# Starting the second SSD group, the convolution taps and the layer norm earlier in a hybrid decoder layer

## The edit

SSD steps 4 to 7 move two units ahead, so that the gap between the two groups is gone. The layer norm's tasks move three to two units ahead and the pointwise products one. The two halves of ln_apply become one task, whose operations on the four tiles are interleaved on VectorE and ScalarE. The pair of taps that VectorE did at the first half of each tile from unit 62 on is now done from unit 54 on.

```diff
     for s in range(8):
-        at = 54 + 2 * s + 2 * (s // NT)
-        put(at, "ssd_a", s)
-        put(at + 2, "ssd_b", s)
-
-    for u in range(56, 72, 2):
+        put(54 + 2 * s, "ssd_a", s)
+        put(56 + 2 * s, "ssd_b", s)
+
+    for u in range(56, 70, 2):
         h[u].sort(reverse=True)
-    put(68, "ln_sum")
-    put(70, "ln_mean")
-    put(72, "ln_square")
-    put(74, "ln_var")
-    put(75, "ln_apply", 0)
-    put(76, "ln_apply", 1)
+    put(65, "ln_sum")
+    put(67, "ln_mean")
+    put(69, "ln_square")
+    put(71, "ln_var")
+    put(73, "ln_apply")
     for f in range(4):
-        put(78 + f, "pw", f)
+        put(77 + f, "pw", f)
...
-                        one, two = 2 * args[0], 2 * args[0] + 1
-                        ln_tanh_of(one)
-                        ln_tanh_of(two)
-                        pw_hi_of(one)
-                        pw_hi_of(two)
+                        ln_tanh_of(0)
+                        ln_tanh_of(1)
+                        pw_hi_of(0)
+                        ln_tanh_of(2)
+                        pw_hi_of(1)
+                        ln_tanh_of(3)
+                        pw_hi_of(2)
+                        pw_hi_of(3)
...
-                    if name == "in" and args[1] == 0 and 2 * args[0] >= 62:
+                    if name == "in" and args[1] == 0 and 2 * args[0] >= 54:
                         convolve(2)
...
-                        one, two = 2 * args[0], 2 * args[0] + 1
-                        ln_scale(one)
-                        ln_scale(two)
-                        ln_affine(one)
-                        ln_affine(two)
-                        ln_silu(one)
-                        ln_silu(two)
-                        pw_lo_of(one)
-                        pw_lo_of(two)
+                        ln_scale(0)
+                        ln_scale(1)
+                        ln_affine(0)
+                        ln_scale(2)
+                        ln_affine(1)
+                        ln_silu(0)
+                        ln_scale(3)
+                        ln_affine(2)
+                        ln_silu(1)
+                        pw_lo_of(0)
+                        ln_affine(3)
+                        ln_silu(2)
+                        pw_lo_of(1)
+                        ln_silu(3)
+                        pw_lo_of(2)
+                        pw_lo_of(3)
```

More of the change, by code:

```diff
@@ L1339, in _ @@
                     elif name == "ln_apply":
-                        if args[0] == 0:
-                            dve.wait_ge(conv_r.sem, conv_r.at(layer, 1))
-                            ts(None, par("lng", 0, 8), par("lng", 0, 8), 0.5, ALU.mult)
+                        dve.wait_ge(conv_r.sem, conv_r.at(layer, 1))
+                        ts(None, par("lng", 0, 8), par("lng", 0, 8), 0.5, ALU.mult)
                         def ln_scale(i):
```

## The program it belongs to

```python
def conformer_conv_mixer(u, w_dw, b_dw, ln_g, ln_b, w_pw):
    a, g = u[..., :CONV_WIDTH], u[..., CONV_WIDTH:]
    h = a * jax.nn.sigmoid(g)
    h = causal_depthwise_conv(h, w_dw, b_dw)
    h = jax.nn.silu(layer_norm(h, ln_g, ln_b))
    return h @ w_pw

def ssd_mixer(z, xbc, dt_raw, conv_w, conv_b, dt_bias, a_log, d_skip, norm_g):
    bsz, s, _ = z.shape
    xbc = jax.nn.silu(causal_depthwise_conv(xbc, conv_w, conv_b))
...
    y = ssd_chunked(xs, dt, a_neg, bm, cm)
    y = y + d_skip.astype(jnp.float32)[:, None] * xs.astype(jnp.float32)
    y = y.reshape(bsz, s, SSD_WIDTH).astype(z.dtype)
    return rms_norm(y * jax.nn.silu(z), norm_g)

def hybrid_layer(x, ...):
    h = rms_norm(x, norm_g)
    u = h @ w_in
...
    o_mla = mla_mixer(...) * jax.nn.silu(g_mla)
    o_conv = conformer_conv_mixer(u_conv, ...) * jax.nn.silu(g_conv)
    o_ssd = ssd_mixer(z, xbc, dt_raw, ...)
    y = jnp.concatenate([o_mla, o_conv, o_ssd], axis=-1) @ w_out
    return x + y
```

## Where the time went without the edit

| what | value |
|---|---|
| median of 3 runs | 1583.46 us (1583.12 to 1583.54) |
| the profiled execution's own time | 1583.54 us |
| its span in the trace | 1581.7 us |
| TensorE busy | 1543.9 us (98%) |
| VectorE busy | 1009.4 us (64%) |
| ScalarE busy | 690.7 us (44%) |
| granted TensorE clock, mean | 0.995 |
| TensorE's longest wait, on VectorE's low parts of the weights | 10.1 us |
| TensorE's waits on VectorE at the first ssd_a, both layers | 4.6 us |
| TensorE not busy between 580 and 600 us (19.68 of 20.00 us busy) | 0.3 us |

### Profiler output for the unedited kernel

The page is one execution under the profiler, slowest core; times in us unless marked ns, Lnnn a source line. Parts: engine busy times, 40 slices in busy tenths (PEclk is TensorE's granted clock), DMA queues, the critical chain, the costliest instruction groups (busy, mean ns, idle before and its releaser), DMA issues.

```text
span 1581.7 us, 18434 instructions
## 1 busy us (share of the span) xinstructions
PE 1543.9 (98%) x7062; PEld 1229.3 (78%) x7062; DVE 1009.4 (64%) x1496; ACT 690.7 (44%) x1014; POOL 44.6 (3%) x86
## 2 busy tenths in 40 slices
PE   7999999999999999999999999999999999999997
PEld 6777777777788887788887877777777887878885
DVE  7544674889988877443454456658898978762321
ACT  7455543334356645222254455433444565452110
POOL 0000000000000000110000000000000000001100
PEclk9999999999999999999999999999999999999999
DMA  5322232122233233544432222222212232235441
GB/s 221 93 90 81 94 91 70 67 67 67 72 111 108 85 93 96 166 143 145 140 100 83 86 81 97 76 67 74 73 67 87 93 121 101 78 107 162 147 136 64
DMA packets 44423, 158.13 MB, mean 100 GB/s; under 512 B 5520, under 2 KB 5808, under 8 KB 44336
## 3 DMA queue, kind: packets, MB, share of 16 engines
q1 hardware_dynamic: 36720, 129.64, 25.3%
q0 software_dynamic: 6464, 23.12, 5.1%
q10 hardware_dynamic: 1152, 4.19, 0.7%
HBM read 148.50 MB, written 8.44 MB: 99 GB/s over the span
## 4 chain that ended last, share of the span: by engine, by line
PE 83%; DVE 9%; ACT 5%; issue 1%; DMA 1%; ACTq 0%; DVEq 0%; POOL 0%; POOLq 0%
PE acc L493 18%; PE acc L495 18%; PE acc L494 18%; PE S L498 6%; PE S L493 3%; PE S L495 3%; PE S L494 3%; PE T L495 3%; PE T L493 3%; PE T L494 3%; DVE wlo L1010 2%; PE O L498 2%; ACT L733 1%; PE T L632 1%; DVE hlo L1093 1%
## 5 line engine op out<-in xcount | busy, mean ns | idle before, releaser
L493 PE MATMUL acc<-hhi,whi 128*128 128x512 f32 (+1 forms) x1504 | 601.8, 400 | 14.1 <-DVE wlo L1010 13.5
L1010 DVE TENSOR_TENSOR wlo<-stage,whi 128x1024 fp32r<-128x1024 f32 (+2 forms) x252 | 300.8, 1197 | 453.9 <-ACT whi L745 451.6
L495 PE MATMUL acc<-hhi,wlo 128*128 128x512 f32 (+1 forms) x1504 | 588.8, 392 | 0.0
L494 PE MATMUL acc<-hlo,whi 128*128 128x512 f32 (+1 forms) x1504 | 588.5, 391 | 0.0
L745 ACT ACTIVATE whi<-stage 128x1024 fp32r<-128x1024 f32 (+2 forms) x252 | 260.1, 1036 | 446.3 <-PE acc L495 227.8
L493 PEld LDWEIGHTS acc<-hhi,whi 128*128 128x128 f32 (+1 forms) x1504 | 282.7, 188 | 78.8 <-DVE wlo L1010 15.1
L495 PEld LDWEIGHTS acc<-hhi,wlo 128*128 128x128 f32 (+1 forms) x1504 | 282.4, 188 | 62.1
L494 PEld LDWEIGHTS acc<-hlo,whi 128*128 128x128 f32 (+1 forms) x1504 | 282.9, 188 | 60.2 <-issue 2.9
L1065 DVE SCALAR_TENSOR_TENSOR cacc<-glu,pv,cacc 128x512 f32<-128x512 f32 x240 | 171.7, 749 | 4.7
L733 ACT ACT_TABLE_LOAD x67 | 86.0, 1283 | 7.4 <-issue 5.1
L733 ACT ACTIVATE prob<-S,cols 128x128 f32<-128x128 f32 (+3 forms) x48 | 25.3, 528 | 117.7 <-DVE cols L1269 117.7
(11 more groups left out here) (229 smaller groups left out, 1557.7 us busy)
## 6 DMA issues: line engine op xcount, KB each, us to landing
stage<-weights SPq DMA_DIRECT2D x236, 512.0 KB, 3.4
y_features<-xg POOLq DMA_DIRECT2D x32, 256.0 KB, 4.1
acsb<-acs_rows POOLq DMA_DIRECT2D x16, 384.0 KB, 4.1
xg<-x_features ACTq DMA_DIRECT2D x8, 512.0 KB, 9.5
xr<-x_features POOLq DMA_DIRECT2D x16, 256.0 KB, 4.2
xr<-y_features POOLq DMA_DIRECT2D x16, 256.0 KB, 4.1
stage<-weights SPq DMA_DIRECT2D x8, 256.0 KB, 2.6
stage<-weights SPq DMA_DIRECT2D x4, 384.0 KB, 3.0
```

The lines of the kernel that those rows point to most:

```text
L493: nc.tensor.matmul(out, a, c, start=start, stop=False)
L494: nc.tensor.matmul(out, a, d, start=False, stop=False)
L495: return nc.tensor.matmul(out, b, c, start=False, stop=stop)
L1010: nc.vector.tensor_tensor(wlo[u % RING][:, 0:w], stage[u % STAGE][:, 0:w], whi[u % RING][:, 0:w].bitcast(F32), ALU.subtract).then_inc(lo_d ...
```

## Timing with the edit

The kernel now needs 1.6% more time.

The changed kernel takes 1608.86 us (median of 4 runs, 1607.62 to 1609.47) against 1583.41 us before: a ratio of 1.0161, 95% interval 1.0146 to 1.0175, so 25.4 us slower. Four more executions on record took 1604.46 and 1610.23 to 1610.40 us. The profiled execution's span is 1604.2 us, 22.5 us more than before (the four timed executions have spans of 1605.8 to 1607.7 us); TensorE is busy for 1549.0 us, 5.1 us more, with the same 7062 matmuls.

The account below looks back on a forecast made before the run. The prediction took TensorE to bound the stretch, busy for all 14.00 us from 472 to 486 us. Waits of 7.9 + 1.5 = 9.4 us a layer, 18.8 us for two, gave 1602 us, range 1591 to 1609.

Parts of the forecast that it names:

- the clock: On TensorE, a clock falling in the longer waits would add time beyond the forecast sum; no size given.
- first and largest term: At SSD step 4's transposes, TensorE waits for the last xbc tile, ready near 494.9 us: 7.9 us a layer.
- The wait for the tile: TensorE at SSD step 4 waits 7.9 us a layer, part of it already ahead of SSD step 3.
- The price with VectorE as it was: Tile finished at 490.67 us, TensorE there at 486.97 us: a wait of 3.7 us even without VectorE delay.
- The taps: Two more taps at units 54, 56, 58 and 60, 1.41 us a pair; three pairs add 4.2 us to full VectorE.
- first pair: The first of the added tap pairs on VectorE, 1.41 us, was expected to be hidden in the load before step 0.
- The layer norm in one burst: No weight split at half way: 18.6 us against three 5.6 us units, about 1.8 us wait, 1.5 more a layer.
- The layer's end: Pointwise unit 3 comes before the last projection unit; no change, as what it frees on VectorE is cover TensorE loses.
- The strongest way to the other side: Tile in time, earlier layer norm removes waits of 2.2 and 0.3 us a layer: 1578.5 us; faster given 0.06.

## Afterwards

### Why the prediction was right, and where its sum fell short

The forecast was 1602 us, in a range of 1591 to 1609 us, slower by a chance of 0.88. The kernel took 1608.86 us. The direction held, and so did the mechanism of the waits. The time lies only 0.14 us inside the upper end, and four of the eight executions on record lie above it, so that it came to lie in the range at all is in part luck. One term was left without a price, the clock, and it is worth 8.7 us in the profiled execution.

**The main cause.** The second SSD group (steps 4 to 7) starts one projection unit (half a tile, 24 matmuls) after the last tile of the xbc input, which completes what it reads, and VectorE, which finishes that tile, is full there: it is busy for 13.18 of 14.00 us. TensorE waits 5.0 us for the tile in each layer. With only those SSD steps put back, the kernel took 1594.81 us and the wait was gone; with only those steps moved, in the kernel before, it took 1594.35 us, 11.4 of the 25.4 us. This was the prediction's first and largest term.

**The wait for the tile, forecast as 7.9 us a layer with the part ahead of SSD step 3.** Measured in the first layer: 5.0 us for the tile and 2.5 us ahead of the SSD multiplications, 7.5 us; in the second 5.0 and 0.6 us. There the clock had already fallen at the first SSD step (granted clock 0.68 from 1220 to 1225 us), so TensorE itself came later to the multiplications; with the layer norm's last task in halves again the clock stayed at 1.00 there, and that wait was 2.5 us. The price with VectorE as it was, forecast as 3.7 us, came out as 3.9 and 3.5 us with the SSD steps moved alone.

**The taps, forecast to make a full VectorE 4.2 us later over three steps, with a first pair hidden.** From the first SSD step's first operation on VectorE to the fourth's it took 47.28 us (434.79 to 482.07) where it had taken 43.32 us (436.93 to 480.25): 3.96 us later. The first pair was hidden: VectorE's idle time for the load ahead of step 0 fell from 1.86 to 0.49 us. Moved alone, the taps cost only 3.5 us, and no wait for the tile appeared, as two more units of cover then stand ahead of it; they get dear only together with the earlier SSD steps. With the taps put back and all else changed the kernel took 1599.51 us, 8.9 us less over its kernel before than the whole change.

**The layer norm in one burst, forecast as 1.5 us of wait more a layer.** The wait behind the burst was 2.40 us where 0.3 us was: 2.1 us more. The prediction set a stretch of 18.6 us, up to the end of the next weight split, against three units of 5.6 us, 16.8 us. The stretch came out as 18.7 us (567.99 to 586.69). The size that was off is that of the units: the three took 16.3 us. The sum also leaves out that before, TensorE had the first pointwise product's 2.9 us in this stretch besides three units of 16.2 us; that product now comes later. With the task in halves again the wait was gone.

**The layer's end, forecast as unchanged.** 2.3 us of gaps after, 2.2 us before. The earlier pointwise products brought nothing there.

**The clock, named in the prediction but given no price.** This is the step that failed. The waits grew by 9.7 and 7.8 us in the two layers, 17.5 us against 18.8 forecast, so the waits alone would have left the time below 1602 us. But the two stretches that the change touches grew by 26.2 us in the profiled execution, measured between the same weight splits of both kernels. The other 8.7 us go with matmuls that start 0.43 instead of 0.23 us apart, most of them behind the new waits, at the lower clock. Over the whole span only 5.1 us of added TensorE time show, because the profiled execution before had two stretches of lower clock elsewhere that the changed kernel's did not have. In a kernel with only the layer norm and the pointwise products moved, profiled in an execution whose clock did not fall, the stretches grew by 4.5 us and the waits by 4.5 us: without the clock the waits are the whole price.

**What the parts make together.** Alone they cost 11.4 (SSD steps), 4.5 (layer norm and pointwise products) and 3.5 us (taps), 19.4 us; together 25.4 us. In the traces their new waits are 7.4, 4.5 and 3.2 us alone, 15.1 us, and 17.5 us together. So 2.4 of the 6.0 us that are missing are waits, by the taps' delay, which counts in full only when the SSD steps have lost their cover. The rest fits the clock, which differs from one execution to the next, but it was not separated.

**The strongest way to the other side, 1578.5 us, did not come.** It asked that the tile be ready in time and that the earlier layer norm remove the waits of 2.2 and 0.3 us a layer. The tile was late, and the layer norm's waits grew: moved alone with the pointwise products, it made the kernel 4.5 us slower.

### What to carry to other kernels

When the bounding engine already runs almost without gaps, moving tasks earlier can only gain what little it waits; every unit of cover taken from it must be checked against the time at which the other engine finishes the input, not the time at which the input's matmuls end. Read that from two rows: the end of the producer's last operation and the start of the consumer's slot in the new order; here the tile's last operation ended at 490.67 us before the change, the new slot of its first reader was at 486.97 us, which gives 3.7 us, and 3.9 and 3.5 us were measured with that move alone. Add a price for the matmuls at the lower clock behind each new wait (here 8.7 us beside 17.5 us of waits). A task that runs as one burst on the engine that also prepares weights must be shorter than the matmuls whose weights are ready: here 18.7 us stood against 16.3.

### What the runs showed of the hardware

A wait of TensorE of a few microseconds can cost more than its own length, and not always the same. Behind the wait of 5.00 us the matmuls started 0.43 us apart until 498.1 us and then 0.23 us apart; behind a wait of 2.40 us they also did so, while behind one of 2.46 us, with the layer norm and the pointwise products moved alone, they ran at full clock in the profiled execution. Behind a wait of 1.7 us that both kernels have, the granted clock from 240 to 250 us was 0.85 in the profiled execution of the kernel before and 1.00 in that of the changed kernel. The 10 runs with the layer norm and the pointwise products moved alone lie between 1584.92 us (mean granted clock 0.998) and 1592.27 us (0.993), against 1581.48 to 1584.21 us for the kernel before on the same chip. The Trainium skill ("TensorE: Matmul & The Clock Gate", section "What's actually happening") says that the window in which TensorE's activity is watched runs freely and does not restart with the kernel, so that the point of change differs from run to run; the spread of these runs agrees with that, but no run here shows the phase itself.
